# Merging the head projections of a bidirectional mLSTM layer with the scan of the previous head

## The chip, the cores and the metric

One Trainium2 chip, eight cores, one program on all of them with different data and no exchange between the cores. The metric is the device time in microseconds of the slowest core. Lower is better.

## The reference, cut to what matters

One trunk layer is run on a latent sequence of 2048 tokens and on two context sequences of 256 tokens per core. The layer is: RMSNorm with adaLN, one input projection that feeds eight mLSTM heads of width 128 and a pooling mixer, an output projection, and a squared-ReLU MLP. The part that the change touches is the mLSTM head:

```python
def step(carry, xs):                     # one chunk of 128 tokens, one direction
    C, n, m = carry
    ...
    s = einsum('bhtd,bhsd->bhts', qc, kc) * exp(dmat - m_t[..., None])
    num = g[..., None] * einsum('bhtd,bhde->bhte', qc, C) + einsum('bhts,bhse->bhte', s, vc)
    den = g * einsum('bhtd,bhd->bht', qc, n) + sum(s, axis=-1)
    h = num / maximum(abs(den), exp(-m_t))[..., None]
    ...
    C_new = g_state[..., None, None] * C + einsum('bhsd,bhse->bhde', wk, vc)
...
h = h_forward + reverse(h_backward)
hm = rmsnorm(h, mlstm_norm_w) * sigmoid(o)
```

Each head needs q, k, v and o, which are four 2048 x 128 slices of the input projection. The scan runs over 16 chunks in both directions for the latent tokens, and over 2 chunks in both directions for each context sequence.

## The kernel before, in words

All instructions are recorded by one helper (`Prog`), which derives the waits from named resources and issues them at one line; so every row of the profile carries line 186, and rows are told apart by tile and shape. Each engine executes its instructions in the order in which the program recorded them. Every read of a PSUM bank by ScalarE (ACT) or VectorE (DVE) also writes a resource `psx<bank>`, so two such reads of one bank follow one another in the recorded order.

The program computes the modulation from `ada_w`, then treats two groups of tokens in turn: group P (512 context tokens, 4 chunks) and group S (2048 latent tokens, 16 chunks). In each group come the norm with transposition, the gates, the heads, the pooling mixer, and for every 512 tokens the output projection and the MLP. Weights stream through two ring buffers, `ring0` and `ring1`. During group P the program also rewrites `w_out`, `w1` and `w2` as bf16 into a scratch tensor `scr_w`: 72 DMA jobs on the POOL queue (`emit_conv`), three of them after each task of group P.

A head is three tasks that `run_tasks` executes one after the other:

- `cf_qk`: for each 512 tokens 16 matmuls for q and 16 for k (128x512), then one transposition of k per chunk. ACT copies q out of PSUM, DVE copies k.
- `cf_vo`: for each chunk 16 matmuls of 256 columns that give v and o. DVE copies v out of PSUM, then ACT writes sigmoid(o).
- `cf_scan`: for i over the chunks of a sequence and for both directions d: scores (PE), mask (DVE, `sTm`), weighted v (ACT, `vw`), scaled state (ACT, `Cbf`), two matmuls for the output, one for the state, the new state `Cst` (DVE), then Abs (ACT), max, reciprocal and scaling (DVE) into `hacc`. At the second visit of a chunk it is finished: Square (ACT), Sqrt (ACT), reciprocal, multiplication with sigmoid(o) (DVE), transposition (PE), and a scaled copy into `R2` (DVE).

For 16 chunks the first visits are the steps with i from 0 to 7, and every step with i from 8 to 15 finishes a chunk. q, k, v and o of a head have one set of buffers, so the projections of the next head are recorded and executed after the scan of this one.

Of the kernel before, what the change touches and what calls it, by code (L numbers as in the profile page):

```python
# [12 lines left out]
AF = mybir.ActivationFunctionType  # L13
# [25 lines left out]
class Prog:  # L39
# [83 lines left out]
    def fence(self, region, fn):  # L123
        pref = region + "/"
        names = [k for k in set(self.last_writer) | set(self.readers) if k.startswith(pref)]
        idx = self._add("dve", fn, reads=(), writes=names)
# [77 lines left out]
def build_program(debug=False):  # L204
# [200 lines left out]
    def _body():  # L405
# [104 lines left out]
        for gi_, G in enumerate(groups):  # L510
# [134 lines left out]
            qT = RXb[:, 0:NT]  # L645
            kT = RXb[:, 2048:2048 + NT]
            ktok = RXb[:, 4096:4096 + nch * 128].rearrange("p (c d) -> p c d", d=128)
            vtok = RXb[:, 6144:6144 + nch * 130].rearrange("p (c d) -> p c d", d=130)
            sigo = RXb[:, 8256:8256 + nch * 128].rearrange("p (c d) -> p c d", d=128)
            hacc = RX[:, 5152:5152 + nch * 128].rearrange("p (c d) -> p c d", d=128)  # L650
            sTm = [RXb[:, 14400 + i * 128:14400 + (i + 1) * 128] for i in range(2)]
            vw = [RXb[:, 14656 + i * 130:14656 + (i + 1) * 130] for i in range(2)]
            Cbf = [RXb[:, 14916 + i * 130:14916 + (i + 1) * 130] for i in range(2)]
            hn = RXb[:, 15176:15304]
            Cst = [RX[:, 7652 + i * 130:7652 + (i + 1) * 130] for i in range(2)]
            w_inv = w_in.rearrange("(k p) n -> p k n", p=128)
            heads = range(NH) if not os.environ.get("MK_HEADS") else range(int(os.environ["MK_HEADS"]))
            for h in heads:
                def lf_qk(slot, h=h):
                    wv = ring_w(slot, 16, 256)  # L660
                    if not first_pass:
                        scr_load(slot, 72 + h)
                        return
                    P.dma("pool", wchan(), lambda e, wv=wv: e.dma_start(out=wv[:, :, 0:128], in_=w_inv[:, :, h * 128:(h + 1) * 128]), writes=[f"ring{slot}"])
                    P.dma("pool", wchan(), lambda e, wv=wv: e.dma_start(out=wv[:, :, 128:256], in_=w_inv[:, :, M + h * 128:M + (h + 1) * 128]), writes=[f"ring{slot}"])
                    scr_store(slot, 72 + h)

                def cf_qk(slot, h=h):
                    wv = ring_w(slot, 16, 256)
                    for tt in range(ntt):  # L670
                        for which in range(2):
                            b = (tt * 2 + which) % 2
                            for k in range(16):
                                P.pe(lambda e, b=b, k=k, which=which, tt=tt: e.matmul(bank(b), lhsT=wv[:, k, which * 128:(which + 1) * 128],
                                                                               rhs=hT[:, k, tt * 512:(tt + 1) * 512], start=(k == 0), stop=(k == 15)),
                                     reads=[f"ring{slot}"] + [hres(k, tt * 4 + j) for j in range(4)], writes=[f"ps{b}"])
                            if which == 0:
                                P.act(lambda e, b=b, tt=tt: e.activation(out=qT[:, tt * 512:(tt + 1) * 512], in_=bank(b), func=AF.Identity, scale=float(DH ** -0.5)),
                                      reads=[f"ps{b}"], writes=[f"RX/q{tt}"])
                            else:  # L680
                                P.dve(lambda e, b=b, tt=tt: e.tensor_copy(out=kT[:, tt * 512:(tt + 1) * 512], in_=bank(b)),
                                      reads=[f"ps{b}"], writes=[f"RX/k{tt}"])
                    for c in range(nch):
                        b = 4 + (c % 2)
                        P.pe(lambda e, b=b, c=c: e.transpose(out=bankb(b)[:, 0:128], in_=kT[:, c * 128:(c + 1) * 128], identity=identb),
                             reads=[f"RX/k{c // 4}", "CB"], writes=[f"ps{b}"])
                        P.dve(lambda e, b=b, c=c: e.tensor_copy(out=ktok[:, c, :], in_=bankb(b)[:, 0:128]), reads=[f"ps{b}"], writes=[f"RX/kt{c}"])
                add_task(lf_qk, cf_qk)

                def lf_vo(slot, h=h):  # L690
                    wv = ring_w(slot, 16, 256)
                    if not first_pass:
                        scr_load(slot, 80 + h)
                        return
                    P.dma("pool", wchan(), lambda e, wv=wv: e.dma_start(out=wv[:, :, 0:128], in_=w_inv[:, :, 2 * M + h * 128:2 * M + (h + 1) * 128]), writes=[f"ring{slot}"])
                    P.dma("pool", wchan(), lambda e, wv=wv: e.dma_start(out=wv[:, :, 128:256], in_=w_inv[:, :, 3 * M + h * 128:3 * M + (h + 1) * 128]), writes=[f"ring{slot}"])
                    scr_store(slot, 80 + h)

                def cf_vo(slot, h=h):
                    wv = ring_w(slot, 16, 256)  # L700
                    P.dve(lambda e: e.memset(vtok[:, :, 128:130], 1.0), writes=["RX/vones"])
                    for c in range(nch):
                        b = 6 + (c % 2)
                        for k in range(16):
                            P.pe(lambda e, b=b, k=k, c=c: e.matmul(bank(b)[:, 0:256], lhsT=hT[:, k, c * 128:(c + 1) * 128], rhs=wv[:, k, :],
                                                                   start=(k == 0), stop=(k == 15)),
                                 reads=[f"ring{slot}", hres(k, c)], writes=[f"ps{b}"])
                        P.dve(lambda e, b=b, c=c: e.tensor_copy(out=vtok[:, c, 0:128], in_=bank(b)[:, 0:128]), reads=[f"ps{b}"], writes=[f"RX/v{c}"])
                        P.act(lambda e, b=b, c=c: e.activation(out=sigo[:, c, :], in_=bank(b)[:, 128:256], func=AF.Sigmoid), reads=[f"ps{b}"], writes=[f"RX/o{c}"])
                add_task(lf_vo, cf_vo)  # L710

                def cf_scan(slot, h=h):
                    for (c0, n, pidx) in G["seqs"]:
                        for d in range(2):
                            if pidx is None:
                                P.dma("sp", f"st{d}", lambda e, d=d: e.dma_start(out=Cst[d][:, 0:128], in_=sC[d, h, :, :]), writes=[f"RX/C{d}"])
                                P.dma("sp", f"st{d}", lambda e, d=d: e.dma_start(out=Cst[d][:, 128:129], in_=sn[d, h, :].rearrange("(p o) -> p o", o=1)),
                                      writes=[f"RX/C{d}"])
                            else:
                                P.dve(lambda e, d=d: e.memset(Cst[d][:, 0:130], 0.0), writes=[f"RX/C{d}"])  # L720
                        visited = {}
                        for i in range(n):
                            for d in range(2):
                                c = c0 + i if d == 0 else c0 + n - 1 - i
                                lane = d * 8 + h
                                sb_, nb_, cb_ = 4 + d, 2 + d, 6 + d
                                msk = maskU if d == 0 else maskL
                                P.pe(lambda e, c=c, sb_=sb_: e.matmul(bank(sb_)[:, 0:128], lhsT=kT[:, c * 128:(c + 1) * 128], rhs=qT[:, c * 128:(c + 1) * 128],
                                                                      start=True, stop=True),
                                     reads=[f"RX/k{c // 4}", f"RX/q{c // 4}"], writes=[f"ps{sb_}"])  # L730
# [40 lines left out]
                        if pidx is not None:  # L771
                            for d in range(2):
                                P.dma("sp", f"oc{d}", lambda e, d=d, pidx=pidx: e.dma_start(out=nC[pidx, d, h, :, :], in_=Cst[d][:, 0:128]), reads=[f"RX/C{d}"])
                                P.dma("sp", f"on{d}", lambda e, d=d, pidx=pidx: e.dma_start(out=nn[pidx, d, h, :].rearrange("(p o) -> p o", o=1), in_=Cst[d][:, 128:129]),
                                      reads=[f"RX/C{d}"])
# [296 lines left out]
```

How the kernel before makes its waits and increments, by code:

```python
            def body(eng):  # L170
                known = {}
                for i in per_eng[ename]:
                    op = ops[i]
                    waits = {}
                    for d in op["deps"]:
                        s, v = sig[d]
                        key = id(s)
                        if known.get(key, 0) >= v:
                            continue
                        if key not in waits or waits[key][1] < v:
                            waits[key] = (s, v)
                    for key, (s, v) in waits.items():
                        eng.wait_ge(s, v)
                        known[key] = v
                    name_, a_, k_ = op["call"]
                    ins = getattr(eng, name_)(*a_, **k_)
                    if sig[i] is not None:
                        s, v = sig[i]
                        ins.then_inc(s, 16 if op["kind"] == "d" else 1)
                if ename == "sp":
                    for s, v in final_waits:
                        if v > 0:
                            eng.wait_ge(s, v)
```

## Time and profile before

| | us |
|---|---|
| device time, median of 2 runs | 7073.03 (6801.95 and 7344.11) |
| the profiled execution: its own time | 6801.95 |
| span of its slowest core (core 4) | 6800.8 |
| spans of the eight cores | 6685.6 to 6800.8 |
| TensorE busy (matmul) | 3790.9 (56%) |
| VectorE busy | 1334.3 (20%) |
| ScalarE busy | 1051.4 (15%) |

The span is that of the slowest core from its first to its last instruction; the execution's own time differs from it by about 1 us. Busy shares are averages over stages with different limits, so the stages have to be read one by one. TensorE's granted clock was between 0.783 and 0.795 of full speed on all cores.

### The profile page before, as it was taken

The numbers are of one execution on the slowest core, as the hardware profiler recorded it, in microseconds if no ns is written. First come the engines' busy times: TensorE is split into PE (matmuls) and PEld (weight loads), VectorE is DVE, ScalarE is ACT, GpSimd is POOL, SyncE is SP. The second block draws the span as 40 slices with busy tenths as digits, with TensorE's granted clock in tenths as the row PEclk, the third lists the DMA queues.
The fourth block names the chain that finished last, engine by engine and source line by source line (L and its number), as shares of the span: only waits on it lengthen the run. The fifth ranks groups of instructions, "written<-read, shape, count | busy, mean of one in ns | idle before, by whom it ended". The sixth has DMA issues, their size and how long they took to land.

```text
span 6800.8 us, 61182 instructions; the slowest of 8 cores (6685.6 to 6800.8 us)
## 1 busy us (share of the span) xinstructions
PE 3790.9 (56%) x20433; PEld 1908.6 (28%) x20433; DVE 1334.3 (20%) x3855; ACT 1051.4 (15%) x2795; POOL 168.7 (2%) x169
## 2 busy tenths in 40 slices
PE   1111111111469944444444445669968986996898
PEld 0110000000234423222222322234433433443343
DVE  0010000000321033333333334421022012102201
ACT  0010000000121023222222222121012002101200
POOL 1101000000000000000000000000000000000000
PEclk9997555555679966666666667789988998998899
DMA  9999999999434431000000000034433443443344
GB/s 120 117 126 105 83 62 94 88 87 87 79 105 155 150 130 59 11 14 14 14 14 14 14 14 8 21 112 155 149 137 129 155 144 122 154 149 136 130 154 144
DMA packets 347029, 638.60 MB, mean 94 GB/s; under 512 B 86244, under 2 KB 267236, under 8 KB 287844
## 3 DMA queue, kind: packets, MB, share of 16 engines
q0 software_dynamic: 264784, 147.99, 24.8%
q1 hardware_dynamic: 81940, 486.70, 21.3%
q8 instruction: 172, 2.82, 0.2%
q14 instruction: 133, 1.09, 0.1%
HBM read 738.57 MB, written 119.55 MB: 126 GB/s over the span
## 4 chain that ended last, share of the span: by engine, by line
PE 52%; DMA 17%; DVE 11%; issue 7%; another core or an unknown queue 6%; ACT 5%; SPq 1%; DVEq 1%; POOL 0%; ACTq 0%; POOLq 0%
PE PS L186 52%; DVE RX L186 7%; DMA ring<-ada_w 5%; DMA ring<-w_in 5%; DMA nn<-RX 3%; DVE STAT L186 2%; ACT R L186 1%; ACT TS L186 1%; ACT RX L186 1%; DMA scr_w<-w_out 1%; DVE TS L186 1%; ACT STAT L186 1%; DMA ring<-scr_w 1%; SPq L186 1%
## 5 line engine op out<-in xcount | busy, mean ns | idle before, releaser
L186 PE MATMUL PS<-ring,R 128*128 128x512 bf16 (+1 forms) x8960 | 1692.5, 352 | 115.7 <-DMA ring<-scr_w 102.1
L186 PE MATMUL PS<-R,ring 128*128 128x512 bf16 x7040 | 1601.5, 391 | 96.4 <-DMA ring<-w_in 73.9
L186 PEld LDWEIGHTS PS<-ring,R 128*128 128x128 bf16 x8960 | 883.8, 99 | 919.8 <-issue 135.6
L186 PEld LDWEIGHTS PS<-R,ring 128*128 128x128 bf16 x7040 | 704.9, 100 | 987.8 <-issue 210.5
L186 PE MATMUL PS<-RX 128*128 128x129 bf16 (+1 forms) x1280 | 227.9, 288 | 1229.6 <-DVE RX L186 1168.2
L186 ACT ACTIVATE TS<-PS 128x512 bf16<-128x512 f32 (+1 forms) x400 | 273.0, 683 | 2335.7 <-PE PS L186 2251.1
L186 PEld LDWEIGHTS PS<-RX 128*128 128x128 bf16 x1280 | 110.3, 110 | 1314.2 <-issue 1306.3
L186 PE MATMUL PS<-CB,RX 128*128 128x128 bf16 x320 | 72.4, 245 | 529.8 <-DVE RX L186 529.5
L186 ACT ACTIVATE RX<-RX,GG 128x129 bf16<-128x129 bf16 (+1 forms) x640 | 222.9, 394 | 788.1 <-DVE RX L186 737.3
L186 PE MATMUL PS<-CB,TS 128*128 128x128 bf16 x640 | 74.6, 309 | 461.8 <-DVE TS L186 461.8
L186 DVE TENSOR_TENSOR R<-TS 128x512 bf16<-128x512 bf16 x320 | 136.1, 425 | 969.3 <-ACT TS L186 969.3
L186 PE MATMUL PS<-SCB,ring 128*128 128x2 bf16 x1536 | 47.6, 165 | 409.8 <-DMA ring<-ada_w 409.8
L186 PEld LDWEIGHTS PS<-CB,TS 128*128 128x128 bf16 x640 | 65.1, 143 | 472.5 <-issue 472.5
L186 DVE CAST RX<-PS 128x128 bf16<-128x128 f32 (+1 forms) x200 | 74.3, 371 | 622.6 <-PE PS L186 622.6
L186 PEld LDWEIGHTS PS<-CB,RX 128*128 128x128 bf16 x320 | 31.7, 100 | 586.8 <-issue 580.8
L186 DVE SCALAR_TENSOR_TENSOR RX<-RX,GG,PS 128x129 f32<-128x129 f32 x320 | 111.7, 349 | 334.0 <-PE PS L186 201.9
L186 ACT ACTIVATE R<-PS,DER 128x128 bf16<-128x128 bf16 x320 | 146.4, 458 | 191.2 <-PE PS L186 146.7
L186 DVE RECIPROCAL STAT<-STAT 128x1 f32<-128x1 f32 x560 | 91.7, 164 | 384.6 <-ACT STAT L186 350.0
L186 DVE MEMSET RX<- 128x130 f32 (+3 forms) x54 | 10.0, 187 | 799.5 <-DMA nn<-RX 798.4
L186 PEld LDWEIGHTS PS<-SCB,ring 128*128 128x128 bf16 x1536 | 45.0, 104 | 412.3 <-issue 412.3
L186 ACT ACTIVATE RX<-PS 128x128 bf16<-128x128 f32 (+1 forms) x200 | 68.3, 341 | 528.3 <-PE PS L186 503.9
L186 ACT ACTIVATE STAT<-PS 128x1 f32<-128x1 f32 x320 | 54.8, 171 | 566.4 <-PE PS L186 566.4
(70 smaller groups left out, 1680.9 us busy)
## 6 DMA issues: line engine op xcount, KB each, us to landing
ring<-scr_w SPq DMA_DIRECT2D x380, 1024.0 KB, 4.8
scr_w<-w POOLq DMA_DIRECT2D x64, 1024.0 KB, 42.0
ring<-ada_w POOLq DMA_DIRECT2D x48, 1024.0 KB, 15.9
ring<-xs SPq DMA_DIRECT2D x40, 1024.0 KB, 4.8
scr_w<-ring SPq DMA_DIRECT2D x20, 1024.0 KB, 12.6
ys<-RX SPq DMA_DIRECT2D x20, 1024.0 KB, 4.3
ring<-w_in POOLq DMA_DIRECT2D x32, 512.0 KB, 17.3
scr_w<-w_out POOLq DMA_DIRECT2D x8, 1024.0 KB, 31.7
```

What stands on the lines that cost most here:

```text
L186: ins = getattr(eng, name_)(*a_, **k_)
```

## The change

The head's tasks become two generators that the program advances in turn. `gen_proj(h)` contains what `cf_qk` and `cf_vo` did and yields 32 times in group S: 8 times for q and k (one block of 16 matmuls each), 8 times for two transpositions of k, 16 times for one chunk of v and o. `gen_scan(h)` is the scan, split into two passes. Pass 1 computes only the states: for each chunk and direction it stores the scaled state in a new buffer `CSB`, computes `vw`, does the state matmul and updates `Cst` (now two buffers per direction). Pass 2 goes through the chunks in order and does for each chunk the scores once, then both directions and the finishing. `vw` is computed again in pass 2. In group S pass 1 yields 32 times and pass 2 yields 48 times: after direction 0 (step A here), after direction 1 (step B) and after the finishing (step T) of each chunk.

`merge(gen_scan(h), gen_proj(h + 1))` records two steps of the scan, then one step of the projection, until both have ended. q, k, v and o have two sets of buffers; the second set lies in the half of `R2` that the pooling mixer writes later. The loads for the next head are issued inside `gen_proj`, and nine conversion jobs follow each head in group P. The number of matmuls of the projections and their shapes are unchanged.

```diff
-                def cf_scan(slot, h=h):
-                        for i in range(n):
-                            for d in range(2):
...
+                    for i in range(n):
+                        for d in range(2):
+                            P.act(... activation(out=CSB[:, d, c, 0:129], in_=Cst[d][cur][:, 0:129], scale=GCv ...
+                            P.act(... activation(out=vwb[vi][:, 0:129], in_=vtok[:, c, 0:129], scale=Wv ...
+                            P.pe(... matmul(bank(cb_)[:, 0:129], lhsT=ktok[:, c, :], rhs=vwb[vi][:, 0:129] ...
+                            P.dve(... scalar_tensor_tensor(out=Cst[d][nx][:, 0:129], in0=Cst[d][cur][:, 0:129] ...
+                            yield
...
+                    for c in range(c0, c0 + n):
+                        P.pe(... matmul(bank(sb_)[:, 0:128], lhsT=kT, rhs=qT ...
+                        for d in range(2):
+                            P.dve(... tensor_tensor(out=sTm[si_], in0=bank(sb_)[:, 0:128], in1=msk ...
+                            P.act(... activation(out=vwb[vi][:, 0:129], in_=vtok[:, c, 0:129] ...
+                            P.pe(... matmul(bank(nb_)[:, 0:129], lhsT=sTm[si_], rhs=vwb[vi][:, 0:129] ...
+                            P.pe(... matmul(bank(nb_)[:, 0:129], lhsT=qT, rhs=CSB[:, d, c, 0:129] ...
+                            P.act(... Abs); P.dve(... max); P.dve(... reciprocal); P.dve(... into hsum[hs])
+                            yield
+                        P.act(... Square); rstd_from(...)   # Sqrt on ACT, reciprocal on DVE
+                        P.dve(... out=hnb[hs] ... sigo[:, c, :]); P.pe(... transpose); P.dve(... out=R2[:, h, ...])
+                        yield
...
+            def merge(ga, gb, ra=2, rb=1):
+                da = db = False
+                while not (da and db):
+                    if not da:
+                        da = drain(ga, ra)
+                    if not db:
+                        db = drain(gb, rb)
+
+            load_unit(0, heads[0], 0)
+            load_unit(1, heads[0], 1)
+            drain(gen_proj(heads[0]))
             for h in heads:
...
+                gs = gen_scan(h)
+                if h + 1 < NH:
+                    merge(gs, gen_proj(h + 1))
+                else:
+                    drain(gs)
+                if rr.get("conv_rate"):
+                    emit_conv(rr["conv_rate"] * 3)
```

## Rows read from the trace of the kernel before

**Rows 1.** Busy time by stage: context heads, their end, a latent projection, its scan.
```profile
core 4: us, PE busy (x) PEld busy (x) DVE busy (x) ACT busy (x) POOL busy (x), PEclk, DMA share, GB/s
548.00:1770.00 1222.00, 185.21 (x1071) 103.51 (x1071) 117.83 (x501) 99.73 (x328) 95.21 (x96) 0.57 1.00 84
1700.00:1770.00 70.00, 23.48 (x136) 13.11 (x136) 15.62 (x67) 13.43 (x44) 2.98 (x3) 0.62 0.37 54
3423.00:3490.00 67.00, 62.89 (x401) 40.41 (x401) 10.87 (x39) 7.83 (x20) 0.00 (x0) 0.93 0.04 17
3490.00:3608.00 118.00, 24.00 (x143) 11.57 (x143) 49.15 (x208) 36.12 (x146) 0.00 (x0) 0.51 0.03 11
```

**Rows 2.** Chain of waits: start, us, what; the starts of two successive projections.
```profile
3423.41 30.39 PE PS L186 x130
...
3608.04 30.24 PE PS L186 x130
```

**Rows 3.** Groups by shape in 3423 to 3490, one projection.
```profile
L186 PE MATMUL PS<-R,ring 128*128 128x512 bf16 x128 | 30.3, 402 | 0.5 <-DVE R L186 0.5
L186 PE MATMUL PS<-ring,R 128*128 128x256 bf16 x256 | 29.9, 281 | 0.4 <-ACT RX L186 0.4
...
L186 ACT ACTIVATE RX<-PS 128x512 bf16<-128x512 f32 x4 | 2.4, 597 | 26.8 <-PE PS L186 26.8
```

**Rows 4.** Busy time in 4 us of the projection's start.
```profile
3423.00:3427.00 4.00, 3.59 (x9) 1.35 (x10) 0.27 (x1) 0.00 (x0) 0.00 (x0) 0.50 0.00 0
```

**Rows 5.** Timeline of the first chunk of v and o.
```profile
3462.89 0.29 DVE L186 CAST RX<-PS 128x128 bf16<-128x128 f32 x1 [2.86 <-PE PS L186]
3463.26 1.28 ACT L186 ACT_TABLE_LOAD   x1 [12.34 <-PE PS L186]
3464.55 0.28 ACT L186 ACTIVATE RX<-PS 128x128 bf16<-128x128 f32 x1
```

**Rows 6.** Timeline of the scan's first step.
```profile
3490.31 0.40 ACT L186 ACTIVATE RX<-RX,GG 128x129 bf16<-128x129 bf16 x1
...
3490.85 0.22 PE L186 MATMUL PS<-RX 128*128 128x129 bf16 x1 [1.21 <-ACT RX L186]
```

**Rows 7.** Timeline of one finishing step of the scan.
```profile
3543.56 0.28 DVE L186 TENSOR_TENSOR RX<-PS,CB 128x128 bf16<-128x128 f32 x1
...
3544.09 0.50 PE L186 MATMUL PS<-RX 128*128 128x129 bf16 x3 [0.74 <-DVE RX L186]
3544.58 0.17 ACT L186 ACTIVATE STAT<-PS 128x1 f32<-128x1 f32 x1 [2.08 <-PE PS L186]
3544.77 0.35 DVE L186 SCALAR_TENSOR_TENSOR RX<-RX,GG,PS 128x129 f32<-128x129 f32 x1 [0.93 <-ACT STAT L186]
...
3545.56 0.35 DVE L186 SCALAR_TENSOR_TENSOR RX<-PS,STAT,RX 128x128 f32<-128x128 f32 x1
3546.00 0.31 ACT L186 ACTIVATE RX<-RX 128x128 bf16<-128x128 f32 x1 [1.25 <-DVE RX L186]
...
3546.80 0.16 DVE L186 RECIPROCAL STAT<-STAT 128x1 f32<-128x1 f32 x1 [0.89 <-ACT STAT L186]
...
3547.56 0.26 PE L186 MATMUL PS<-CB,RX 128*128 128x128 bf16 x1 [2.97 <-DVE RX L186]
...
3548.14 0.28 DVE L186 TENSOR_TENSOR RX<-PS,CB 128x128 bf16<-128x128 f32 x1
```

**Rows 8.** Timeline of the scan's first Sqrt.
```profile
3535.36 0.31 ACT L186 ACTIVATE RX<-RX 128x128 bf16<-128x128 f32 x1 [1.13 <-DVE RX L186]
...
3535.83 1.28 ACT L186 ACT_TABLE_LOAD   x1
...
3537.43 0.16 DVE L186 RECIPROCAL STAT<-STAT 128x1 f32<-128x1 f32 x1 [2.17 <-ACT STAT L186]
```

**Rows 9.** Groups by shape in 2648 to 4141, the eight latent heads.
```profile
L186 ACT ACT_TABLE_LOAD x16 | 20.5, 1283 | 99.1 <-PE PS L186 98.5
```

**Rows 10.** Busy time in 50 us of the pooling mixer.
```profile
4150.00:4200.00 50.00, 37.15 (x149) 15.46 (x149) 19.22 (x29) 9.54 (x16) 0.11 (x1) 0.91 0.06 22
```

More of the change, by code:

```diff
@@ L643, in _body @@
                 checkpoint("gates")
[L645 to L651, printed above, removed]
@@ L777, in _body, with sets @@
-            run_tasks()
+            R2flat = R2[:].rearrange("p k t -> p (k t)")
+            SETB = [RXb, R2flat[:, 16384:32768]]
+            SETP = ["RX/s0", "R2/s1"]
+            def sets(si):
+                Bf = SETB[si]
+                return dict(
+                    qT=Bf[:, 0:NT], kT=Bf[:, 2048:2048 + NT],
+                    ktok=Bf[:, 4096:4096 + nch * 128].rearrange("p (c d) -> p c d", d=128),
+                    vtok=Bf[:, 6144:6144 + nch * 130].rearrange("p (c d) -> p c d", d=130),
+                    sigo=Bf[:, 8256:8256 + nch * 128].rearrange("p (c d) -> p c d", d=128),
+                    pre=SETP[si])
@@ new lines, in _body @@
+            T0 = 10304
+            sTm = [RXb[:, T0 + i * 128:T0 + (i + 1) * 128] for i in range(4)]
+            vwb = [RXb[:, T0 + 512 + i * 130:T0 + 512 + (i + 1) * 130] for i in range(6)]
+            hnb = [RXb[:, T0 + 1292 + i * 128:T0 + 1292 + (i + 1) * 128] for i in range(2)]
+            F0 = (T0 + 1548) // 2
+            hsum = [RX[:, F0 + i * 128:F0 + (i + 1) * 128] for i in range(2)]
+            Cst = [[RX[:, F0 + 256 + (d * 2 + j) * 130:F0 + 256 + (d * 2 + j + 1) * 130] for j in range(2)] for d in range(2)]
@@ new lines, in _body, with load_unit @@
+            CSB = R2flat[:, 16384 + 10304:16384 + 10304 + 32 * 130].rearrange("p (d c x) -> p d c x", d=2, x=130)
+            w_inv = w_in.rearrange("(k p) n -> p k n", p=128)
+            heads = list(range(NH))
+            def load_unit(slot, h, kind):
+                wv = ring_w(slot, 16, 256)
+                si = 72 + 8 * kind + h
+                if not first_pass:
+                    scr_load(slot, si)
+                    return
+                c0_ = (0 if kind == 0 else 2 * M) + h * 128
+                c1_ = (M if kind == 0 else 3 * M) + h * 128
+                P.dma("pool", wchan(), lambda e: e.dma_start(out=wv[:, :, 0:128], in_=w_inv[:, :, c0_:c0_ + 128]), writes=[f"ring{slot}"])
+                P.dma("pool", wchan(), lambda e: e.dma_start(out=wv[:, :, 128:256], in_=w_inv[:, :, c1_:c1_ + 128]), writes=[f"ring{slot}"])
+                scr_store(slot, si)
@@ new lines, in gen_proj @@
+            def gen_proj(h):
+                S = sets(h % 2)
+                pre = S["pre"]
+                wv = ring_w(0, 16, 256)
+                for tt in range(ntt):
+                    for which in range(2):
+                        b = which
+                        for k in range(16):
+                            P.pe(lambda e: e.matmul(bank(b), lhsT=wv[:, k, which * 128:(which + 1) * 128], rhs=hT[:, k, tt * 512:(tt + 1) * 512],
+                                                    start=(k == 0), stop=(k == 15)),
+                                 reads=["ring0"] + [hres(k, tt * 4 + j) for j in range(4)], writes=[f"ps{b}"])
+                        if which == 0:
+                            P.act(lambda e: e.activation(out=S["qT"][:, tt * 512:(tt + 1) * 512], in_=bank(b), func=AF.Identity, scale=float(DH ** -0.5)),
+                                  reads=[f"ps{b}"], writes=[f"{pre}q{tt}"])
+                        else:
+                            P.dve(lambda e: e.tensor_copy(out=S["kT"][:, tt * 512:(tt + 1) * 512], in_=bank(b)),
+                                  reads=[f"ps{b}"], writes=[f"{pre}k{tt}"])
+                        yield
+                if h + 1 < NH:
+                    load_unit(0, h + 1, 0)
+                for c in range(nch):
+                    b = c % 2
+                    P.pe(lambda e: e.transpose(out=bankb(b)[:, 0:128], in_=S["kT"][:, c * 128:(c + 1) * 128], identity=identb),
+                         reads=[f"{pre}k{c // 4}", "CB"], writes=[f"ps{b}"])
+                    P.dve(lambda e: e.tensor_copy(out=S["ktok"][:, c, :], in_=bankb(b)[:, 0:128]), reads=[f"ps{b}"], writes=[f"{pre}kt{c}"])
+                    if c % 2 == 1:
+                        yield
+                wv1 = ring_w(1, 16, 256)
+                P.dve(lambda e: e.memset(S["vtok"][:, :, 128:130], 1.0), writes=[f"{pre}vones"])
+                for c in range(nch):
+                    b = c % 2
+                    for k in range(16):
+                        P.pe(lambda e: e.matmul(bank(b)[:, 0:256], lhsT=hT[:, k, c * 128:(c + 1) * 128], rhs=wv1[:, k, :], start=(k == 0), stop=(k == 15)),
+                             reads=["ring1", hres(k, c)], writes=[f"ps{b}"])
+                    P.dve(lambda e: e.tensor_copy(out=S["vtok"][:, c, 0:128], in_=bank(b)[:, 0:128]), reads=[f"ps{b}"], writes=[f"{pre}v{c}"])
+                    P.act(lambda e: e.activation(out=S["sigo"][:, c, :], in_=bank(b)[:, 128:256], func=AF.Sigmoid), reads=[f"ps{b}"], writes=[f"{pre}o{c}"])
+                    yield
+                if h + 1 < NH:
+                    load_unit(1, h + 1, 1)
@@ new lines, in drain @@
+            def drain(g_, nsteps=None):
+                k_ = 0
+                for _ in g_:
+                    k_ += 1
+                    if nsteps is not None and k_ >= nsteps:
+                        return False
+                return True
+            def merge(ga, gb, ra=2, rb=1):
[5 more added lines that the diff above has]
+                        db = drain(gb, rb)
```

201 lines of the change are left out of this document (84 added, 117 removed).

## The prediction

> **What bounds the kernel now.** I read the busy shares first: TensorE 56%, VectorE 20%, ScalarE 15%. No engine is full, so I read stage by stage. The two stages that the change touches differ. In the context heads (548 to 1770 us) the DMA share is 1.00 with TensorE busy 185 of 1222 us [rows 1]: the conversion jobs and the weight loads set the pace. Only in the last 70 us the share falls to 0.37. In the latent heads the DMA share is 0.03 to 0.04, and projection and scan alternate: 67 us with TensorE busy 62.9 at a granted clock of 0.93, then 118 us with TensorE busy 24.0, DVE 49.2 and ACT 36.1, clock 0.51 [rows 1]. From one projection to the next are 184.6 us [rows 2]. The scan is a latency chain: no engine is half busy, and each operation waits for the one before. A finishing step shows it: each start is released by the previous end [rows 7], 4.58 us from mask to mask.
>
> The merge hides the 67 us if the scan's chain goes on while TensorE projects. All engines take instructions in recorded order, so the question is what the projection's evacuations put into the ACT and DVE queues ahead of the chain. I go through the 40 rounds of one latent merge.
>
> **The pure chunk of pass 2.** From rows 7, start to start: mask to output matmul 0.53, to Abs 0.49, to the scaling 0.98, of which 0.18 goes because the state update (it starts 0.19 after Abs, and max could start then) moves to pass 1: 0.80. Then the next mask on DVE, at most 0.35. Step A is 2.17 us. Step B is 0.53 + 0.49 + 0.80 + 0.44 to Square = 2.26. Step T: Square to reciprocal 0.80, to the transposition 0.76, to the next mask 0.58 = 2.14. Since DVE records the mask of direction 1 behind the scaling of direction 0, nothing of it overlaps: 6.6 us per chunk, 105 us for 16. So pass 2 alone takes nearly the 118 us of the whole scan before. The scan does not get shorter by being split.
>
> **Rounds 1 to 8, q and k.** Sixteen 128x512 matmuls take 30.3/128 x 16 = 3.8 us at clock 0.93 [rows 3], 3.5 at full clock, 7 at half. After a k block the two state matmuls find their `vw` ready. After a q block they don't: ACT has recorded the copy of q (0.60 [rows 3], plus 0.1) ahead of the next `CSB`, `vw`, `CSB` (0.40 each [rows 6]) and from the last `vw` to its matmul are 0.54 [rows 6]: 2.4 us. A pair costs 2 x 3.5 + 2.4 + 0.6 (four small matmuls) = 10.0, four pairs 40, and 2.5 more because TensorE comes out of a scan at clock 0.50 [rows 4] and needs some 5 us to rise: 43 us. The bounds are this and 69 us (4 x (14 + 3.3)) if it stays at half clock. I take 43, since the pooling mixer, busy 37.2 of 50 us in bursts like these, holds 0.91 [rows 10].
>
> **Rounds 9 to 16, transpositions and the rest of pass 1.** The loop of a direction is state update 0.35 + 0.1, `CSB` 0.40, `vw` to matmul 0.54, matmul to update 0.5 = 1.9 us, the other direction inside it. The lower bound is ACT's four operations, 1.6, the upper both loops in series, 3.8. I take 2.0: 16 us.
>
> **Rounds 17 to 32, v and o.** A block V is 16 matmuls of 256 columns: 29.9/256 x 16 = 1.87 us at 0.93 [rows 3], 1.75 at full, 3.5 at half clock. Behind it DVE copies v, 0.37 later ACT may touch the bank, and there the trace shows the table load of Sigmoid: it begins only after the bank is free, takes 1.28, and the Sigmoid follows with 0.28 [rows 5]. Sqrt also needs a load, as Square to reciprocal took 2.07 with it [rows 8] and 0.80 without [rows 7]. Before, that is two loads per head, 16 for eight [rows 9]. Now Sigmoid and Sqrt alternate. The pattern repeats every three rounds: A B V, T A V, B T V, with two chunks (13.1 us), three V and four loads.
> - V between B and T: Square stands on ACT behind the Sigmoid, which waits for V. Output matmul to Square becomes 0.3 + V + 0.2 + 0.37 + 0.28 = V + 1.15 instead of 1.73.
> - V between A and B: DVE's mask and ACT's `vw` stand behind the evacuation. Matmul to matmul becomes 0.3 + V + 0.2 + 0.37 + 1.28 + 0.28 + 0.54 = V + 3.0 instead of 2.17.
> - V between T and A: V + 2.8 instead of 1.1.
> - Two loads of Sqrt: 2.6.
>
> The cycle is 13.1 - 0.6 + 0.8 + 1.7 + 2.6 + 3V = 17.6 + 3V. V comes after pauses of 5 to 7 us of small matmuls, as in the scan, which runs at 0.51 [rows 1]; so V = 3.5 and the cycle is 28.1 us. At full clock it would be 22.9. For 16/3 cycles: 150 us (or 122). The copies of v and the Sigmoids cost nothing before, since they ran beside TensorE's matmuls; that cover is gone.
>
> Here the Trainium skill speaks against the change. Its page "ScalarE: Activation LUTs", section "Rules for kernel authors", says to group functions by table set and finish one set before switching; the trace agrees that a switch costs, at 1.28 us [rows 5, 8].
>
> **Rounds 33 to 40.** The last 16 of the 80 scan steps have no projection left: 16/3 chunks x 6.6 = 35 us.
>
> **Sum.** One merge takes 43 + 16 + 150 + 35 = 244 us against 184.6, so +59.4, seven times: +416. The last head's scan runs alone: 16 x 1.9 + 105 = 135 against 118: +17. The first projection is unchanged. The new prefetch of the start state is in these figures (it is off the path). The extra fence and the second buffers cost nothing that the chain sees. Context heads: a DMA share of 1.00 leaves no room while jobs are open, and the loads still go through POOL's queue behind conversion jobs (nine together now), and SP's scratch stores behind the loads. The last scan no longer has to follow the conversions: a gain of at most the 70 us tail. At the start the next two heads' loads wait in POOL's queue ahead of the first nine jobs, a loss of like size. I take 0, with 70 to both sides. So 6802 + 433 = 7235 us.
>
> This is made against the profiled execution, 6801.95 us. The median of 7073.03 lies between it and one execution that is 8% longer; the forecast is for executions like the profiled one.
>
> **Rivals.**
> 1. V runs at full clock. For it: TensorE is busier in the merge than in the old scan. Against: 12 busy us in 28 with pauses of over 5 us. Merge 216, total 6802 + 7 x 31 + 17 = 7040. Chance 0.16.
> 2. q and k stay at half clock as well: 69 instead of 43 us, +182: 7415. Chance 0.08.
> 3. The other side: the evacuations don't hold the chain, and V fills the pauses of pass 2. A merge is then 43 + 16 + 105 = 164, 21 us less than 184.6, total 6802 - 7 x 21 + 17 = 6675. It decides in the three-round cycle: below (184.6 - 43 - 16 - 35)/5.33 = 17.0 us the merge is a gain, and its two chunks alone are 13.1. For it: TensorE, DVE and ACT are each under half busy. Against: ACT idled 12.34 us before the Sigmoid's load [rows 5] rather than do the load ahead, so a queue stands behind a waiting instruction. Chance 0.07.
> 4. Each table switch costs twice its row, because the engine drains around it: 4 x 16/3 x 7 = 149 loads x 1.28 = +191: 7425. Against: 2.07 - 0.80 = 1.27 us, the load's own time and no more [rows 7, 8]. Chance 0.05. The same page, section "What ACT_TABLE_LOAD costs", gives about 2.66 us per switch; the trace disagrees, with 1.27.
> 5. Half of the terms that V adds overlap with the chain, cycle 17 to 20 us: within 2% of before, about 6850. Chance 0.10.
>
> The forecast itself has 0.54. Two per cent, 136 us, is about what a measurement of this kernel can tell from no change. The range goes from rival 1 with the better context stage (6970) to rivals 2 and 4 with the worse one (7480). Faster by over 2% is rival 3, 0.07; within 2% is rival 5 and the edge of rival 1, 0.12; slower 0.81.
>
> **What would show it.** Latent merges of about 244 us. About 8 + 1 + 149 table loads in the latent heads instead of 16. In rounds 17 to 32 Square begins right after a Sigmoid, and TensorE waits on ACT's `vw` after V. Granted clock near 1.0 at a merge's start, 0.5 to 0.6 after. The output projection and MLP keep their length. Wrong would be: V blocks of 1.75 us (rival 1); scan operations that run while V does (rivals 3, 5); gaps after table loads (4); a context stage that moved by over 70 us.

## The result and the profile after

The change makes the kernel slower. The median is 7234.16 us (7117.45 to 7475.5, 14 runs) against 6808.38 us (6730.82 to 7344.11, 12 runs); the ratio of comparable executions is 1.0556, 95% interval 1.0501 to 1.0611. The forecast was 7235 us, range 6970 to 7480, as 1.064 of the profiled execution. In some executions of either kernel the cores of one die show a lower granted clock and take some per cent longer; the medians contain them, and the ratios here and below leave them out. That the median lies within a microsecond of the forecast is therefore luck: the comparable executions took 7117 to 7202 us. In the forecast's own terms the ratio gives 1.0556 x 6802 = 7180 us, 55 us less than forecast.

The slowest core of the profiled execution is core 7 (7297.5 us). It and core 6 take 170 us longer than the others behind the latent heads. I read core 4 throughout, the core of the rows before, with a span of 7153.2 us.

The latent heads are best measured from the first matmul of their first projection to the first matmul of the pooling mixer's own weights. Timeline of core 4, kernel before:

```profile
2673.93 8.86 PE L186 MATMUL PS<-R,ring 128*128 128x512 bf16 x32
...
4160.47 0.38 PE L186 MATMUL PS<-RX,PW 128*128 128x512 bf16 x1 [0.30 <-DVE RX L186]
```

and the kernel after:

```profile
2627.20 3.19 PE L186 MATMUL PS<-R,ring 128*128 128x512 bf16 x7
...
4517.28 0.38 PE L186 MATMUL PS<-RX,PW 128*128 128x512 bf16 x1
```

That is 1486.5 us before and 1890.1 after, +403.6. On all eight cores the stretch is 1487 to 1492 before and 1888 to 1896 after, so it is a far steadier measure than the time of the whole kernel, and I compare the experiments by it. The start of the latent heads is at 2593 us before and 2601 after (mean of the eight cores), and the stretch behind them takes 2640 us before and 2636 after on core 4. All but some microseconds of the loss lies in the latent heads.

Chain of waits of the kernel after, core 4, the starts of two successive merges, which answer to [rows 2]:

```profile
3429.75 5.65 PE PS L186 x17
...
3666.79 4.90 PE PS L186 x17
```

237.0 us a merge, against 184.6; on the mean 236.8 for the seven merges, against 183.8 for the same span of the kernel before (six heads, 2872.1 to 3974.7 on core 4). Busy time of the four parts of that merge (columns as in [rows 1]):

```profile
3429.80:3472.40 42.60, 35.13 (x145) 14.63 (x146) 6.77 (x18) 12.52 (x36) 0.00 (x0) 0.87 0.00 1
3472.40:3486.30 13.90, 5.54 (x33) 2.96 (x32) 7.51 (x30) 9.43 (x29) 0.00 (x0) 0.71 0.23 77
3486.30:3627.00 140.70, 60.95 (x310) 39.34 (x310) 31.58 (x134) 46.50 (x109) 0.00 (x0) 0.62 0.00 1
3627.00:3665.00 38.00, 8.76 (x45) 3.93 (x43) 13.65 (x59) 9.73 (x42) 0.00 (x0) 0.50 0.09 31
```

Rounds 1 to 8 took 42.6 us, at a clock of 0.87, rounds 9 to 16 13.9 us. The rest, rounds 17 to 40, took 180.5 us, up to the next merge at 3666.79: 144 to the end of the last V block at 3630.15 and 36.6 behind it (the cut at 3627 lies inside that block).

In the latent heads the groups by shape now show 154 table loads where [rows 9] has 16 (153 of them behind the first projection's, the number that the expectations below use):

```profile
L186 ACT ACT_TABLE_LOAD x154 | 197.6, 1283 | 341.3 <-DVE R L186 179.2 <-DVE RX L186 142.7 <-PE PS L186 13.3
```

What they do is seen in the timeline of a V block between direction 0 and direction 1 of a chunk (core 4, kernel after):

```profile
3499.03 0.27 PE L186 MATMUL PS<-RX 128*128 128x129 bf16 x1 [0.74 <-DVE RX L186]
...
3499.20 3.30 PE L186 MATMUL PS<-ring,R 128*128 128x256 bf16 x16
3499.51 0.17 ACT L186 ACTIVATE STAT<-PS 128x1 f32<-128x1 f32 x1 [2.15 <-PE PS L186]
...
3500.31 0.35 DVE L186 TENSOR_SCALAR RX<-PS,STAT 128x128 f32<-128x128 f32 x1
...
3502.61 0.29 DVE L186 CAST RX<-PS 128x128 bf16<-128x128 f32 x1 [1.94 <-PE PS L186]
3502.82 0.28 DVE L186 TENSOR_TENSOR RX<-PS,CB 128x128 bf16<-128x128 f32 x1
3502.98 1.28 ACT L186 ACT_TABLE_LOAD   x1 [3.30 <-DVE RX L186]
3504.27 0.28 ACT L186 ACTIVATE RX<-PS 128x128 bf16<-128x128 f32 x1
3504.45 0.40 ACT L186 ACTIVATE RX<-R,GG 128x129 bf16<-128x129 bf16 x1
...
3505.10 0.22 PE L186 MATMUL PS<-RX 128*128 128x129 bf16 x1 [2.59 <-ACT RX L186]
```

Read it by the idle times. TensorE finishes V at 3502.5. VectorE has waited 1.94 us with the copy of v at the head of its queue, and the mask of direction 1, whose scores were ready long before, starts 0.2 us after that copy. ScalarE waited 3.30 us, loads a table, does the Sigmoid, and only then `vw`, which needed nothing of V. TensorE then waits 2.59 us for `vw`. From output matmul to output matmul are 6.07 us, where the same two matmuls without V between them are 2.04 us apart (3487.32 to 3489.36 in the same timeline). Beside V run only Abs to the scaling of direction 0, which end at 3500.7; the mask and `vw` of direction 1 stand behind the evacuation, and TensorE stands still until they are done.

One cycle of three rounds, from output matmul to output matmul of direction 0, in TensorE's timeline (V stands behind 3580.09, 3590.89 and 3599.28):

```profile
3580.09 0.27 PE L186 MATMUL PS<-RX 128*128 128x129 bf16 x1 [0.74 <-DVE RX L186]
...
3586.36 0.22 PE L186 MATMUL PS<-RX 128*128 128x129 bf16 x1 [2.48 <-ACT RX L186]
...
3590.89 0.27 PE L186 MATMUL PS<-CB,RX 128*128 128x128 bf16 x1 [4.25 <-DVE RX L186]
...
3596.93 0.22 PE L186 MATMUL PS<-RX 128*128 128x129 bf16 x1 [2.43 <-ACT RX L186]
...
3599.28 0.27 PE L186 MATMUL PS<-RX 128*128 128x129 bf16 x1 [2.08 <-DVE RX L186]
...
3606.57 0.26 PE L186 MATMUL PS<-CB,RX 128*128 128x128 bf16 x1 [3.50 <-DVE RX L186]
...
3607.68 0.27 PE L186 MATMUL PS<-RX 128*128 128x129 bf16 x1 [0.74 <-DVE RX L186]
```

This one takes 27.6 us; the cycles of all merges take 26.7 to 28.9 us, 27.35 on the mean.

The 403.6 us add up so: seven merges at +53.0 (236.8 against 183.8) are 371, the last scan alone takes 132 us against 110 before, and the first merge starts 10 us late. There the first matmul of the scan waits for the start state, whose loads were issued at 2708.65, when the first projection ended:

```profile
2716.22 0.27 PE L186 MATMUL PS<-RX 128*128 128x129 bf16 x1 [8.07 <-ACT RX L186]
```

### The profile page after: what moved, and what is told of

The parts are those of the page before. It is cut to its first block, busy times and chain, and to the rows that moved or that the text cites. A ratio compares the mean times of both kernels' runs of the same rounds, so it can differ in the third digit from the quotient of the medians.

```text
span 7297.5 us, 61686 instructions; the slowest of 8 cores (7093.4 to 7297.5 us)
## 1 busy us (share of the span) xinstructions
PE 4186.5 (57%) x20273; PEld 2029.5 (28%) x20273; DVE 1348.3 (18%) x3857; ACT 1328.5 (18%) x3253; POOL 168.3 (2%) x169
## 4 chain that ended last, share of the span: by engine, by line
PE 52%; DMA 20%; ACT 9%; DVE 9%; issue 6%; another core or an unknown queue 3%; DVEq 0%; POOL 0%; ACTq 0%; SPq 0%; POOLq 0%
PE PS L186 52%; DMA scr_w<-w 8%; DVE RX L186 6%; DMA ring<-ada_w 5%; DMA ring<-w_in 5%; ACT L186 3%; ACT RX L186 2%; ACT R L186 2%; DVE STAT L186 1%; ACT TS L186 1%; ACT STAT L186 1%; DVE TS L186 1%; DMA scr_w<-w_out 1%; DVE R L186 1%
## 5 line engine op out<-in xcount | busy, mean ns | idle before, releaser
L186 PE MATMUL PS<-ring,R 128*128 128x512 bf16 (+1 forms) x8960 | 2011.5, 397 | 98.1 <-DMA ring<-scr_w 96.9
L186 PE MATMUL PS<-R,ring 128*128 128x512 bf16 x7040 | 1718.8, 410 | 170.2 <-DMA ring<-w_in 157.3
L186 PEld LDWEIGHTS PS<-ring,R 128*128 128x128 bf16 x8960 | 1004.5, 113 | 1054.2 <-issue 411.1
L186 PEld LDWEIGHTS PS<-R,ring 128*128 128x128 bf16 x7040 | 728.6, 104 | 1129.5 <-issue 586.3
L186 PE MATMUL PS<-RX 128*128 128x129 bf16 (+1 forms) x560 | 141.1, 257 | 905.7 <-ACT RX L186 587.5
L186 PE MATMUL PS<-CB,RX 128*128 128x128 bf16 x240 | 57.6, 259 | 561.9 <-DVE RX L186 561.9
L186 PEld LDWEIGHTS PS<-RX 128*128 128x128 bf16 x560 | 57.5, 103 | 1019.6 <-issue 1014.2
L186 ACT ACTIVATE R<-RX,GG 128x129 bf16<-128x129 f32 x320 | 127.7, 399 | 638.5 <-DVE RX L186 629.1
L186 PE MATMUL PS<-RX,R 128*128 128x129 bf16 x160 | 37.6, 247 | 328.7 <-ACT RX L186 315.0
L186 DVE COPY R<-PS 128x128 bf16<-128x128 bf16 (+1 forms) x100 | 38.4, 417 | 576.3 <-PE PS L186 575.5
```

The costliest lines, as they stand in the source:

```text
L186: ins = getattr(eng, name_)(*a_, **k_)
```

## The experiments

All times of the latent heads are from core 4; where the other cores of that execution differ by more than 10 us the range over all eight stands behind it. Ratios are to the kernel before on the same chip. Where a kernel has one or two comparable executions the ratio is only a rough check, and the stretch of the latent heads carries the verdict. The one execution of kernels 1, 4 and 6 has two cores that took 60 to 170 us longer than each of the other six, and it was set against one execution of the kernel before; by those six cores the ratios are about 1.03, 1.02 and 0.93.

| kernel | latent heads, us | forecast | ratio to before |
|---|---|---|---|
| before | 1487 | | 1 |
| changed | 1890 | 1920 | 1.056 |
| 1. nothing merged | 1692 | 1627 | 1.045 (one) |
| 2. no Sigmoid | 1698 | 1700 to 1710 | 1.031 to 1.033 |
| 3. late evacuation | 1694 (1655 to 1694) | 1660 | 1.021 to 1.028 |
| 4. half of V | 1702 | 1700 | 1.034 (one) |
| 5. late, one Sigmoid | 1529 (1524 to 1549) | 1565 | 1.004 to 1.013 |
| 6. pipelined scan, apart | 1046 (1042 to 1136) | 1170 | 0.954 (one) |
| 7. pipelined scan, merged | 820 | 880 | 0.902 to 0.906 |
| 8. V apart | 1642 (1641 to 1678) | 1575 | 1.021 |
| 9. merged, Sigmoid back | 1070 | 1075 | 0.948 |

**1. Nothing merged.** The two-pass scan stays, and the projection follows it.

```diff
-                    merge(gs, gen_proj(h + 1))
+                    drain(gs)
+                    drain(gen_proj(h + 1))
```

> The two-pass scan is kept, but nothing is interleaved: the whole scan of a head, then the whole projection of the next. Theory (the projection's evacuations stand in the in-order queues of ScalarE and VectorE ahead of the scan's chain): a latent head is 67 us of projection and 30 + 105 = 135 us of scan, 202 us against 184.6 before, so about +17 x 8 = +140 us, ratio to before about 1.02, faster than the changed kernel (1.056). Rival (the split into two passes itself costs the time, not the merge): the ratio stays near 1.05. Table loads in the latent heads fall from 153 to about 16.

1692 us: 198 less than changed, so the merge itself costs, but 65 more than I forecast, and 205 more than the kernel before. So half of the loss was there before anything was merged: it comes with the two passes and the start state, and the merge adds the other half. The rival was half right. Two windows of one head (core 4), projection and scan:

```profile
2991.00:3059.00 68.00, 63.82 (x401) 40.80 (x401) 10.90 (x38) 8.11 (x21) 0.00 (x0) 0.92 0.05 17
3059.00:3200.00 141.00, 26.27 (x127) 9.79 (x127) 51.35 (x207) 47.54 (x178) 0.00 (x0) 0.50 0.03 9
```

The scan takes 141 us, not 135. Its chain of waits begins with the start state:

```profile
3058.38 0.33 SPq L186
...
3058.86 4.61 DMA RX<-sC
...
3064.01 1.77 DMA RX<-sC
3065.86 1.99 DMA RX<-sn
```

The program records these loads on SyncE (SP) behind the weight load for ring 1 (3058.38), which waits for the end of the projection; so they are issued at 3058.86, when the scan wants to begin, and cost 9 us of each head. In the merged kernel they are issued at 3630.71 and hide behind rounds 33 to 40. I had taken them as hidden in both.

**2. No Sigmoid.** o is copied with Identity; the Sigmoid is left out.

```diff
-  activation(out=S["sigo"][:, c, :], in_=bank(b)[:, 128:256], func=AF.Sigmoid)
+  activation(out=S["sigo"][:, c, :], in_=bank(b)[:, 128:256], func=AF.Identity)
```

> The Sigmoid of o is left out (o is copied with Identity), so the output isn't the reference's; every ScalarE instruction stays in place with the same size, only the table switches go. Theory: some 135 to 150 of the 153 table loads in the latent heads go at 1.28 us each, all of them on the chain: 4 x 1.28 = 5.1 us per three-round cycle (27.6 becomes 22.5), 180 to 190 us in all, ratio to before about 1.028. Rival (the engine drains around a switch, so a load costs twice its row): some 380 us less, ratio about 1.00. Rival (the loads lie beside V and cost little): ratio stays above 1.045.

One table load is left in the latent heads, and they get 192 us shorter. 153 loads x 1.28 us = 196 us. So nearly every load was on the chain, at its own duration and no more; the rival of a double price is out.

**3. Late evacuation.** The copy of v and the Sigmoid of a V block are recorded after the next two scan steps.

```diff
+                    yield
                     P.dve(... tensor_copy(out=S["vtok"][:, c, 0:128], in_=bank(b)[:, 0:128]))
                     P.act(... activation(out=S["sigo"][:, c, :], in_=bank(b)[:, 128:256], func=AF.Sigmoid))
-                    yield
```

> The copy of v and the Sigmoid of o are recorded after the next two scan steps instead of right behind their matmuls; nothing else is moved. Theory: ScalarE and VectorE no longer wait for the block V inside the chain, and V lies beside the finishing of a chunk. By hops the three-round cycle becomes 13.1 + 1.8 (B to T) + 2.9 (A to B, with the Sqrt load) + 3.6 (T to A, where the scores still stand behind V) = 21.4 us instead of 27.6: some 230 us less, ratio to before about 1.022. Rival (V's matmuls themselves hold the chain, because the scan's next matmul stands behind them on TensorE): at most 1 us per cycle less, ratio above 1.045.

1694 us on core 4, 1655 to 1694 on the eight cores: 196 to 235 less, near the 230. There are as many table loads as before (156), so this gain is not from them but from the waiting, some 20 us of it from a faster V: from its first matmul to its end V takes 3.2 us on the mean of core 4 instead of 3.4. Moving two lines behind a `yield` is worth as much as taking the Sigmoid away.

**4. Half of V.** The V blocks sum over 8 of the 16 parts of the contraction; the other half of v and o is left out.

```diff
-                    for k in range(16):   # v, o
+                    for k in range(8):
```

> The blocks V of v and o sum over 8 of the 16 parts of the contraction, so half their matmuls are left out and the output isn't the reference's; the evacuations stay. Theory: V is on the chain with its full length at half clock (3.3 to 3.5 us), so each cycle loses 3 x 1.7 = 5.1 us, 16 x 7 blocks x 1.7 = 190 us, and the first projection and the context heads some 20 us: ratio to before about 1.026. Rival (V is hidden beside the scan's chain, as the merge intends, and the rest comes from the table loads and hops): ratio stays above 1.045.

1702 us, 188 less. Some 15 of these are the first projection's, 173 remain for 16 x 7 blocks, 1.5 us each. The chain of waits shows one three-round cycle by the V blocks at its start and end:

```profile
3501.99 2.10 PE PS L186 x10
...
3524.64 2.10 PE PS L186 x10
```

This cycle is 22.65 us; on the mean they take 22.7 instead of 27.35, so 1.5 us less for each of the three blocks, where V itself is 1.7 us shorter (1.7 instead of 3.4). V is on the chain with nearly its whole length.

**5. Late evacuation and one Sigmoid a head.**

```diff
+                    yield
                     P.dve(... tensor_copy(out=S["vtok"][:, c, 0:128] ...))
-                    P.act(... activation(out=S["sigo"][:, c, :], ..., func=AF.Sigmoid))
-                    yield
+                    P.act(... activation(out=S["sigo"][:, c, :], ..., func=AF.Identity))
+                P.act(lambda e: e.activation(out=S["sigo"], in_=S["sigo"], func=AF.Sigmoid), ...)
```

> The changed kernel with the evacuation of V recorded after the next two scan steps (as in the run before), and o copied plain, with one Sigmoid over all chunks of a head at its end. Theory: with the table switches gone too, what is left of V in the three-round cycle is TensorE's own order: the next output matmul or the scores stand behind V. 13.1 + 0 (B to T) + 1.5 (A to B) + 3.6 (T to A) = 18.2 us instead of 27.6, less 25 us for the Sigmoids at the ends: the latent heads take about 1565 us instead of 1890 (before: 1487), ratio to before about 1.01. Rival (waiting evacuations are all of it, so that V is then free): 1420 us or less, ratio below 0.99.

1529 us. TensorE's timeline of one three-round cycle:

```profile
3304.06 0.22 PE L186 MATMUL PS<-RX 128*128 128x129 bf16 x1 [1.70 <-DVE RX L186]
...
3304.17 2.85 PE L186 MATMUL PS<-ring,R 128*128 128x256 bf16 x16
3307.60 0.26 PE L186 MATMUL PS<-CB,RX 128*128 128x128 bf16 x1 [0.58 <-DVE RX L186]
...
3308.77 3.40 PE L186 MATMUL PS<-ring,R 128*128 128x256 bf16 x16
3312.00 0.22 PE L186 MATMUL PS<-RX 128*128 128x129 bf16 x1
...
3315.25 3.56 PE L186 MATMUL PS<-ring,R 128*128 128x256 bf16 x16
3318.65 0.22 PE L186 MATMUL PS<-R 128*128 128x128 bf16 x1
...
3321.57 0.22 PE L186 MATMUL PS<-RX 128*128 128x129 bf16 x1 [1.77 <-DVE RX L186]
```

This cycle is 17.5 us (forecast 18.2), and they take 16.8 on the mean, against 27.35 in the changed kernel. Behind the first V TensorE waits 0.58 us for the chain: that V is free. Behind the other two the next matmul of the scan starts with no wait on another engine: there TensorE's own order holds the chain. This merge is still not faster than the kernel before (1529 against 1487). Most of its cycle is pass 2 itself: a chunk without V takes 6.4 us in rounds 33 to 40 of the changed kernel (3640.27 to 3665.86 for four), so two are 12.8 us.

**6 and 7. A pipelined scan, apart and merged.** So the chain was the thing to change. Pass 2 is recorded as a pipeline over chunks: in iteration t the scores and the mask of chunk t, the output matmuls, Abs, max, reciprocal and scaling of t-1, Square and Sqrt of t-2, the finishing of t-3. Both directions share a PSUM bank and one instruction each for mask, Abs, max and reciprocal; pass 1 keeps `vw` for pass 2, and the copy of the finished chunk and that of the transposed k go from VectorE to ScalarE. So these kernels change the order, the number of instructions and the engine of some of them at once. The blocks V are evacuated one step late, and o gets one Sigmoid a head. In the second kernel each iteration is merged with one V block and a transposition of k.

```diff
+            for t in range(nch + 3):
+                P.pe(scores of t);  P.dve(mask of t, both directions, 256 columns)
+                P.act(Square of t-2);  P.act(Sqrt of t-2)
+                P.pe(four output matmuls of t-1);  P.act(Abs of t-1, both)
+                P.dve(reciprocal, multiplication of t-3)
+                P.dve(max, reciprocal of t-1, both);  P.dve(scale);  P.dve(scale and add)
+                yield
+                P.pe(transposition of t-3);  P.act(scaled copy of t-3)
...
+                    merge(gen_p1(h), gen_qk(h + 1), 2, 1)
+                    merge(gen_p2(h), gen_tv(h + 1), 1, 1)
```

> Nothing merged. Pass 2 is recorded as a pipeline over chunks (mask of chunk t, output matmuls, Abs, max, reciprocal and scaling of t-1, Square and Sqrt of t-2, finishing of t-3), both directions share one PSUM bank, one mask, one Abs, one max and one reciprocal; pass 1 computes vw ahead of the scaled state and keeps it for pass 2. Theory (the scan is a latency chain, not a throughput limit, so recorded order decides): pass 1 takes some 22 us, pass 2 19 iterations of about 2.6 us = 50 us, with 67 us of projection and 6 us for the start state 145 us a head instead of 184.6: latent heads about 1170 us, ratio to before about 0.95. Rival (the engines' own work bounds the scan): DVE's and ScalarE's busy times of 49 and 36 us a head allow no more than a tenth off, latent heads above 1400 us.

> The same pipelined scan, merged: two steps of pass 1 to one block of q or k, one iteration of pass 2 to one V block with a transposition of k; evacuations one step late, o copied plain, one Sigmoid a head. Theory (a merge pays once no evacuation and no chain stands in the queues): 43 us of pass 1 with q and k, 19 iterations of 2.7 to 3.3 us with V at full clock, 4 us for the Sigmoid: about 105 us a head, latent heads about 880 us, ratio to before about 0.91. Rival (V stays at half clock): 4.5 us an iteration, 133 us a head, latent heads about 1075 us, ratio about 0.94. Rival (merging never pays here): no faster than the same scan apart.

Apart: 1046 us on core 4, where the forecast was 1170. On cores 4 to 7 it is 1042 to 1047, on the other four 1075 to 1136. Timeline of core 4, the first matmuls of the latent heads and the first of the pooling mixer's own weights:

```profile
2510.39 1.91 PE L189 MATMUL PS<-R,ring 128*128 128x512 bf16 x4
...
3556.85 0.38 PE L189 MATMUL PS<-RX,PW 128*128 128x512 bf16 x1
```

Windows of one head on core 4: projection, start state with scan, then its pass 1 and its pass 2:

```profile
2653.00:2712.00 59.00, 58.66 (x401) 38.96 (x401) 7.18 (x20) 11.09 (x35) 0.00 (x0) 0.97 0.05 19
2712.00:2782.00 70.00, 21.84 (x127) 12.36 (x127) 39.15 (x145) 40.30 (x148) 0.00 (x0) 0.52 0.06 18
2723.00:2743.00 20.00, 9.71 (x42) 4.34 (x42) 10.55 (x34) 17.95 (x62) 0.00 (x0) 0.50 0.00 1
2743.00:2782.00 39.00, 11.59 (x84) 7.81 (x83) 27.74 (x109) 17.39 (x79) 0.00 (x0) 0.50 0.00 1
```

Pass 2 takes 39 us where the changed kernel's takes about 102 (its last scan alone is 132 us, of which pass 1 is some 30), with the same matmuls, and pass 1 20. A head is 129 us, forecast 145: pass 2 took 39 instead of 50, the projection 59 instead of 67, the start state 11 instead of 6. ScalarE is busy 17.95 of 20 us in pass 1, so that is near a throughput limit; in pass 2 DVE is busy 27.7 of 39, the most of any engine. The scan's busy time fell too, from 51 to 39 us on DVE and from 48 to 40 on ScalarE against kernel 1, but its length fell from 141 to 70; how much of that is order alone and how much fewer instructions was not run apart. The projection is 8 us shorter, as the transpositions of k now stand between the V blocks.

Merged: 820 to 822 us on all eight cores, 0.902 to 0.906 of before. Of the 667 us gained on the kernel before, 441 came with the scan apart and 226 with the merge. One merge (core 4): the parts with q and k, with V, and the whole:

```profile
2685.10:2720.90 35.80, 35.44 (x189) 17.61 (x189) 12.03 (x38) 19.77 (x63) 0.00 (x0) 0.93 0.05 13
2720.90:2780.50 59.60, 34.54 (x341) 29.05 (x338) 31.15 (x125) 27.04 (x117) 0.00 (x0) 0.93 0.09 32
2685.10:2781.70 96.60, 70.55 (x529) 46.87 (x529) 43.82 (x165) 48.00 (x184) 0.00 (x0) 0.92 0.07 24
```

96.6 us a head (129 apart). With q and k TensorE is busy 35.4 of 35.8 us, so pass 1 is free. The granted clock stays at 0.93 in the part with V, where the changed kernel had 0.62. I ran the same kernel in a second series.

> The merged pipelined scan unchanged, for its time against the kernel before in five rounds. Theory: 0.904 of before, as in its first run (6032 to 6059 against 6688 us), since the latent heads took 820 instead of 1487 us. Rival (the gain of the first run came partly from the state of the chip): above 0.92.

It had one comparable execution, 6051 us, against five of before at 6697 to 6753 us, ratio 0.896 to 0.904; its latent heads took 822 us on core 4. The gain of about 10% holds.

**8. V apart.** The changed kernel with only q, k and the transpositions merged.

```diff
-                    merge(gs, gen_proj(h + 1))
+                    gp = gen_proj(h + 1)
+                    for _ in range(nch):
+                        drain(gs, 2);  drain(gp, 1)
+                    drain(gs);  drain(gp)
```

> The changed kernel with only q, k and the transpositions merged into pass 1; the rest of the scan is then recorded without projection, and the V blocks stand together behind it. Theory (the loss sits in rounds 17 to 32, the merge of rounds 1 to 16 pays): 43 + 14 + 105 + 30 = 192 us a merge instead of 237, latent heads about 1575 us, which is faster than nothing merged (1692), ratio to before about 1.01. Rival (any merge costs): above 1692 us.

1642 us: 248 less than changed and 50 less than nothing merged, so the first half of the merge pays and the second loses. The miss of 67 is the start state again, which the chain of waits shows behind the V blocks:

```profile
3378.49 4.51 DMA RX<-sC
3383.55 1.70 DMA RX<-sC
3385.34 1.95 DMA RX<-sn
```

From 3378.5 to 3388.2, where pass 1 starts, are 9.7 us; for seven merges that is 68 us.

**9. The Sigmoid put back.** The merged pipeline with a Sigmoid for every chunk.

> The merged pipelined scan with one thing put back: Sigmoid for every chunk instead of once a head, so Sigmoid and Sqrt alternate in every iteration. Theory (ScalarE is in order, so each switch of 1.28 us stands in front of Abs and the copies of the iteration): an iteration of 3.3 us becomes 3.3 + 2.56 = 5.9 us, 16 x 2.56 - 4.5 (the Sigmoid of a head's end and its two switches) = +36 us a merge, latent heads about 1075 us instead of 820, ratio to before 0.94; and TensorE, now idle for over 3 us an iteration, falls to half clock there. Rival (the pipeline has room for the switches, since ScalarE is busy under half of the time): less than 10 us a merge, latent heads below 890 us.

1070 us instead of 820, ratio 0.948 (interval 0.942 to 0.955). The whole execution has 284 table loads on this core:

```profile
L189 ACT ACT_TABLE_LOAD x284 | 364.4, 1283 | 271.9 <-DVE R L189 108.8 <-DVE RX L189 91.5 <-DVE STAT L189 49.2
```

224 of them are in the latent heads, 208 more than in kernel 7, and these got 250 us longer, 1.2 us for each. ScalarE was under half busy in the merge (48.0 of 96.6 us), and still the switches came out at nearly full price. With them TensorE's granted clock in the part with V is 0.72 instead of 0.93: it falls to its lower level for a part of the time, not throughout. What of the 250 us is the clock's was not run apart.

## Why the prediction was right

By its own steps:
- Bound before: the scan is a latency chain. Kernel 6 supports it: with the same matmuls pass 2 takes 39 us instead of about 102, while the busiest engine's time falls far less. It does not show that recorded order alone does it.
- Rounds 1 to 8: forecast 43 us, measured 42.6, and that close by luck. The first q block and two of the four k blocks took 5.3 to 5.5 us, so all eight took 34 us where the forecast had 30.5, and the hops beside them took 2.1 to 2.2 us a pair instead of 3.0.
- Rounds 9 to 16: forecast 16, measured 13.9.
- The three-round cycle: forecast 28.1, measured 27.35 on the mean. The cycle shown goes leg by leg, forecast first: A to B with V 6.5 and 6.3; B to T 4.6 and 4.5; T to A with V 6.3 and 6.0; A to B 2.2 and 2.4; B to T with V 7.5 and 7.3; T to A 1.1 and 1.1. V took 3.2 to 3.6 us (forecast 3.5). The terms were tested one by one: V nearly in full (kernel 4), the loads at 1.28 us (2), the waiting of the queues (3).
- Rounds 33 to 40: forecast 35, measured 36.6.
- The merge: forecast 244, measured 237.0. The difference is in rounds 17 to 32 (144 us for 150) and 9 to 16.
- The last scan alone: forecast 135, measured 132 (first state matmul at 4376.36, last transposition at 4508.09). But the last scan before took 110 us (4039.51 to 4149.87 on core 4), not 118, so the change there is +22 and not +17.
- Table loads in the latent heads: forecast 158, measured 154.
- Sum for the latent heads: +433 forecast, +403.6 measured.
- Context heads: forecast 0, within 70 either way. The pooling mixer of the context group began at a mean of 1716 us before and 1704 after on the eight cores, and the latent heads at 2593 and 2601.
- The start state was taken as off the path. That is right for six of the seven merges. It cost 10 us in front of the first, the "unchanged" first projection, and nothing warned that the rest depends on rounds 33 to 40; kernels 1 and 8 lost 9 us a head to it.
- That the two passes lose by themselves was in the sum (135 against 118), but too small without the start state: kernel 1, with nothing merged, stands 205 us above the kernel before, where these terms gave 140.

The upper end of the range, 7480, should have been 7485 to 7495 by its own terms (7415 and 7425 with 70 more); nothing hangs on it. One of the signs of being wrong, scan operations that run while V does, did appear: Abs to the scaling of direction 0. They end 1.8 us before V and free nothing, so the sign was drawn too widely.

Rival 1 (V at full clock) is excluded by the clock of 0.62 and by kernel 4. Rival 2 is excluded by 0.87 in rounds 1 to 8, rival 4 by kernel 2. Rival 5 needed a cycle of 17 to 20 us, and it is 27.35. Rival 3 (the evacuations don't hold the chain) is what the changed kernel doesn't do and kernel 5 does in part: with late evacuations its V between B and T is free. Not tried was a version of the changed kernel with other places for V and nothing else changed, so how much of kernel 5's remaining loss is TensorE's order between T and A is known from one timeline only.

## What to carry to other kernels

Interleaving two streams on in-order engines hid little here where an instruction had to wait at the head of its queue: record the evacuation of a block one step after the block, and look at each engine's queue, not at its busy share. Before merging, shorten the chain itself; this scan gained more by being recorded as a pipeline over chunks with shared instructions (184.6 to 129 us a head) than by having work put into its pauses, and then the merge paid too (129 to 96.6). Run the split without the merge first: here it alone was half of the loss. Where small loads share a queue with a weight load that waits for its buffer, look at when they are issued. Keep functions of different tables apart: a switch of 1.28 us cost 1.2 to 1.3 us in either merged kernel (2 and 9), though ScalarE was busy for only 79 of 237 us in the changed kernel's merge and for 48 of 97 us in the one into which kernel 9 puts the switches.

## What the runs showed of the hardware

The table load for an activation starts only after the wait of that activation is over: ScalarE idled 3.30 us and then loaded for 1.28 us. The whole price of 153 loads was 192 us.

The same 528 or 529 matmuls of one head's merge were granted different clocks, by how they were spread: 0.65 in the changed kernel, where TensorE was busy 111 of 237 us with pauses of up to 4.8 us in the part with V; 0.79 in kernel 9, busy 84 of 131 us; and 0.92 in the pipelined merge, busy 71 of 97 us, with pauses of 0.7 to 1.3 us between the V blocks. Most of the 40 us by which TensorE's busy time fell from the first to the last is the clock, since the matmuls are the same.

The loads of the start state (64 KB and 0.5 KB for each direction), when they are issued only as the scan wants to begin, delay it by 9 to 10 us (kernels 1 and 8, and the first merge of the changed kernel).
